# Sample tokens moved from a tail of their own into the second sequence's channel mixers

**Trace summary.** One profiled execution on the slowest core, in us unless ns is written; L12 is line 12 of the kernel. 1 busy time (PEld: TensorE's weight loads), 2 busy tenths in 40 slices (PEclk: granted clock), 3 DMA queues, 4 the chain that ended last, 5 costly groups with the idle time before them and its releaser, 6 DMA issues.

```text
span 2710.9 us, 39038 instructions; the slowest of 8 cores (2685.1 to 2710.9 us)
## 1 busy us (share of the span) xinstructions
PE 2341.5 (86%) x12816; PEld 1206.2 (44%) x12816; DVE 1045.9 (39%) x1519; ACT 1072.8 (40%) x1945; POOL 433.5 (16%) x333
## 2 busy tenths in 40 slices
PE   2796888799999999899998888999999998973445
PEld 1464545444444444443665454444444444432322
DVE  3455665432232332423456654222313314125441
ACT  3453479934133252341554699321312203112111
POOL 1354332010100100102543321100101001000000
PEclk9898999999999999999999999999999999985558
DMA  7498653156585765659576743455656656453326
GB/s 191 79 115 116 123 91 69 43 201 223 184 260 180 244 215 196 229 190 222 138 161 175 144 94 102 156 187 194 220 181 228 205 165 240 159 185 129 121 69 229
DMA packets 83280, 450.69 MB, mean 166 GB/s; under 512 B 10178, under 2 KB 29458, under 8 KB 52658
## 3 DMA queue, kind: packets, MB, share of 16 engines
q1 hardware_dynamic: 74306, 390.36, 45.2%
q0 software_dynamic: 8784, 57.86, 12.9%
HBM read 460.61 MB, written 144.74 MB: 223 GB/s over the span
## 4 chain that ended last, share of the span: by engine, by line
PE 75%; DVE 8%; DMA 6%; issue 5%; ACT 4%; POOL 1%; DVEq 0%; POOLq 0%; SPq 0%; ACTq 0%
PE pbank L941 23%; PE pbank L955 11%; PE pbank L748 9%; PE pbank L889 8%; PE pbank L901 4%; PE pbank L925 4%; DMA pb<-arena 3%; PE pbank L775 3%; PE pbank L815 2%; DMA arena<-wb_b 2%; DVE arena L1539 1%; ACT arena L1195 1%; DVE arena L1425 1%; PE pbank L975 1%; DMA arena<-xp 1%
## 5 line engine op out<-in xcount | busy, mean ns | idle before, releaser
L941 PE MATMUL pbank<-arena 128*128 128x512 bf16 x2816 | 617.0, 381 | 8.4 <-DVE arena L1354 8.4
L941 PEld LDWEIGHTS pbank<-arena 128*128 128x128 bf16 x2816 | 275.6, 98 | 340.5 <-issue 16.9
L748 PE MATMUL pbank<-arena 128*128 128x512 bf16 x1344 | 330.7, 392 | 36.6 <-DVE arena L1354 28.4
L955 PE MATMUL pbank<-arena 128*128 128x512 bf16 x1408 | 305.2, 379 | 0.0
L1451 DVE TENSOR_TENSOR arena<-pbank,arena 128x512 bf16<-128x512 f32 x176 | 121.7, 692 | 468.7 <-PE pbank L941 451.7
L1093 ACT ACTIVATE arena<-arena 128x1024 bf16<-128x1024 f32 (+1 forms) x99 | 104.0, 1050 | 431.8 <-DVE arena L1460 287.8
L1211 ACT ACTIVATE arena<-pbank 128x512 f32<-128x512 f32 x176 | 105.1, 597 | 410.1 <-PE pbank L941 409.9
L1740 POOL TENSOR_TENSOR arena<-arena 128x512 bf16<-128x512 f32 x64 | 80.7, 1264 | 1117.8 <-DVE arena L1435 1117.8
L1170 ACT ACTIVATE arena<-pbank 128x512 bf16<-128x512 f32 (+1 forms) x400 | 235.6, 592 | 49.6 <-PE pbank L825 44.1
L889 PE MATMUL pbank<-arena 128*128 128x512 bf16 x1024 | 231.5, 379 | 0.0
L748 PEld LDWEIGHTS pbank<-arena 128*128 128x128 bf16 x1344 | 133.6, 101 | 186.1 <-issue 64.3
(11 more groups left out here) (150 smaller groups left out, 3021.3 us busy)
## 6 DMA issues: line engine op xcount, KB each, us to landing
arena<-wb_b SPq DMA_DIRECT2D x207, 1024.0 KB, 6.5
arena<-xp SPq DMA_DIRECT2D x64, 512.0 KB, 9.5
sb<-cb SPq DMA_DIRECT2D x32, 1022.0 KB, 9.5
wb_b<-wb POOLq DMA_DIRECT2D x23, 1024.0 KB, 16.2
yp<-arena POOLq DMA_DIRECT2D x32, 512.0 KB, 3.9
arena<-wb_b SPq DMA_DIRECT2D x18, 768.0 KB, 5.5
arena<-cb SPq DMA_DIRECT2D x48, 256.0 KB, 2.9
arena<-wa POOLq DMA_DIRECT2D x10, 1024.0 KB, 14.6
```

The costliest lines, as they stand in the source:

```text
L748: mm = pe.matmul(PB(it["bank"]), w[:, c8, it["c0"]:it["c0"] + 128], hT[:, c8, t * 512:(t + 1) * 512], start=(c8 == 0), stop=(c8 == 7))
L941: mm = pe.matmul(PB(bank), w[:, c8, c0 + (fc % 2) * 128:c0 + (fc % 2 + 1) * 128], h2T[:, c8, :], start=(c8 == 0), stop=(c8 == 7))
L955: mm = pe.matmul(PB(it["bank"]), aT[:, 8 * part + f, j * 128:(j + 1) * 128], w[:, f, :], start=(part == 0 and f == 0), stop=(part == 2 and ...
```

**Starting point.**

| what | value |
|---|---|
| median of 3 runs | 2711.15 us (2708.75 to 2955.39) |
| profiled execution, its own time | 2713.06 us |
| its span, slowest core | 2710.9 us (cores 2685.1 to 2710.9) |
| PE busy | 2341.5 us, 86% |
| DVE, ACT, POOL busy | 1045.9, 1072.8, 433.5 us |
| chain that ended last | PE 75%, DVE 8%, DMA 6%, issue 5%, ACT 4% |
| gate and up matmuls (L941), 128x512 | 2816, 617.0 us busy |
| PE waits in the first 220 us | 40.2 us for the first norms (L1332), 28.4 us for PSUM tiles read by DVE (L1354) |
| clock granted to TensorE, mean of the core | 0.942 |

**Computes.**

```python
def _sample_layer(x, cache_a, caches_b, ...):          # 16 tokens on each core, one position each
    qa, ka, va, qb, kb, vb, gate_a, gate_b = _project(x, pos, norm1_g, w_in)
    oa, _ = _gathered_attention(qa, k_all, v_all, ...)  # 16 heads, 2 key heads, 128 cached rows + the new one
    for gi, (win, dil) in enumerate(((128, 1), (512, 4), (2048, 16))):
        o, lse = _gathered_attention(qb[gi], kg_all, vg_all, dil)   # 4 heads, 128 strided rows + the new one
    ob = _merge_dilated(outs, lses, x.dtype)
    y = _finish(x, oa, ob, gate_a, gate_b, w_pa, w_pb, w_o, norm2_g, w_gu, w_down)

def _finish(...):
    m = gate_a * (oa @ w_pa) + gate_b * (ob @ w_pb)
    x = x + m @ w_o
    gu = _rmsnorm(x, norm2_g) @ w_gu
    return x + (silu(gu[..., :D_FF]) * gu[..., D_FF:]) @ w_down     # D_MODEL 1024, D_FF 2816
```

**Patch.** The tail, its drain of all engines and its second pass over the weights are gone. The sample tokens' work is put between the items of the second sequence's channel mixers. Groups 1 and 2 take the attention: rotary and the new keys in group 1's gu, scores of one token at a time from group 1's dn to group 2's gu, values from there to the end of group 2. Group 3 takes gates, pa, pb, wo, gu and dn, on the prompt's weight slots while these are loaded. Queries go to DRAM as bfloat16 and come back by a DMA that broadcasts one token's row to 128 partitions, where PE did this with a selection matrix. Keys and values are loaded apart, each in a ring of two. Cosine and sine tables are loaded and waited for in four tiles of 512 columns, the staging ring for states has three buffers for two, and the sample projection goes through it too.

```diff
--- before.py
+++ after.py
...
-        self.slots += [("tail", 0, n) for n in ["g0", "g1", "g2", "g3", "pa0", "pa1"] + B_SLOTS[6:]]
...
+                    if last and oc % 2:
+                        self.add("s_gate", 1.8, i=oc // 2, n=self.number[s, g, "g%d" % (oc // 2)], bank=self.ring8())
...
+                if (s, g) == (1, 2):
+                    self.sample_scores((None, 6, None, 7, None, 8, None, 9)[oc])
...
+            if last:
+                for n in range(2):
+                    self.add("s_wo", 1.8, i=n, n=self.number[s, g, "wo%d" % n], bank=self.ring8())
+                self.nid += 1
+                self.add("s_norm", nid=self.nid - 1)
...
+                if s == 1:
+                    self.sample_step(g, fc)
...
+                        if (s, g) == (1, 1) and j == 3:
+                            self.sample_scores(3 * n + part)
+                        if (s, g) == (1, 2) and j % 2:
+                            self.sample_values(banks[4 - 4 * n + self.sv % 4])
...
+                        self.add("s_dn", (1.8, 1.8, 1.4)[part], n=n, part=part, m=m, bank=banks[4 - 4 * n + 3])
...
+        if s == 1:
+            self.nid += 1
+            self.add("s_final", nid=self.nid - 1)
...
+    def sample_scores(self, b):
+        if b is not None:
+            self.add("s_scores", b=b)
+            if b:
+                self.sample_load(b + 1)
+    def sample_values(self, bank):
+        b = self.sv
+        if b == NS:
+            self.add("s_new", 1.2, bank=bank)
+        elif b < NS:
+            self.add("s_values", 1.2, b=b, bank=bank)
+            if b + 2 < NS:
+                self.add("s_loadv", b=b + 2)
+                self.add("s_cast", b=b + 2)
+        self.sv += 1
+    def sample_step(self, g, fc):
+        if g == 1:
+            if fc in (2, 4, 6, 8, 10):
+                self.add("s_rope", i=fc // 2 - 1)
+            if fc == 12:
+                self.add("s_query")
+            if fc == 14:
+                self.add("s_newkey")
+            if fc == 18:
+                self.sample_load(0)
+                self.sample_load(1)
+        if g == 2:
+            if fc % 2 and fc < 12:
+                self.sample_scores(10 + fc // 2)
+            if fc == 10:
+                self.add("s_loadv", b=0)
+                self.add("s_loadv", b=1)
+            if fc == 13:
+                self.add("s_exp")
+                self.add("s_cast", b=0)
+                self.add("s_cast", b=1)
+            if fc >= 16:
+                self.sample_values(self.ring8())
+        if g == 3:
+            if fc == 2:
+                self.add("s_hT", 0.6, bank=self.ring8())
+            for i in ([0, 1] if fc == 3 else [fc // 2] if fc % 2 and fc > 3 else []):
+                self.add("s_gu", 1.8, i=i, n=self.number[1, 3, "gu%d" % i], bank=self.ring8())
     def final_norm(self, s, g):
         for j in range(4):
@@ -485,7 +577,7 @@
         then = 0.0
         clock = 0.0
         US = dict(z=1.73, sz=1.8, r=.22, ks=.5, v=1.73, scores=.43, values=.21, turn=.6, gate=1.73, pa=1.73, pb=.43,
-                  wo=1.73, gu=3.46, dn=1.5)
+                  wo=1.73, gu=3.46, dn=1.5, s_gate=1.8, s_pa=1.8, s_wo=1.8, s_gu=1.8, s_dn=1.7)
         for it in self.items:
             if it["what"] == "begin":
                 phase = ("a", it["s"])
...
-            for e in ("pe", "act", "dve", "pool"):
-                sp.wait_ge(*E.at("stage_" + e, 0))
-            sample()
+            move_caches(len(bulk))
...
+            def s_tokens(lhs, it, kind, free):
+                i, n = it["i"], it["n"]
+                w = weights(n)
+                claim(it["bank"], free, i)
+                for c8 in range(8):
+                    mm = pe.matmul(PB(it["bank"])[0:NS, :], lhs[:, c8, :], w[:, c8, :], start=(c8 == 0),
+                                   stop=(c8 == 7))
+                mm.then_inc(*E.hit(kind, i))
+                w_used[n] = (kind, i)
...
+            def s_values(it):
+                b = it["b"]
+                va, O = S_va[b % 2], PB(it["bank"])
+                claim(it["bank"], "s_o", b)
+                if b == 0:
+                    pe.wait_ge(*E.at("s_exp", 0))
+                    pe.wait_ge(*E.at("s_ones", 1))
+                pe.wait_ge(*E.at("s_va", b))
+                for f in range(2):
+                    pe.matmul(O[:, 8 * f:8 * f + 8], va[:, f, :], S_pt[:, b * 28 + f:b * 28 + 16:2], start=True,
+                              stop=True)
+                for h in range(4):
+                    for g in range(3):
+                        c = b * 28 + 16 + 4 * g + h
+                        mm = pe.matmul(O[:, 16 + h:17 + h], va[:, 2 + 4 * g + h, :], S_pt[:, c:c + 1], start=(g == 0),
+                                       stop=(g == 2))
+                mm.then_inc(*E.hit("s_pv", b))
...
+            def s_cast(it):
+                b = it["b"]
+                act.wait_ge(*E.at("s_v%d" % (b % 2), (b, 3)))
+                act.wait_ge(*E.at("s_pv", b - 2) if b >= 2 else E.at("s_ones", 1))
+                act.copy(S_va[b % 2][:, :, 0:64], S_v[b % 2].rearrange("p (h e) -> p h e", h=14)
+                         ).then_inc(*E.hit("s_va", b))
...
+            def s_scores(it):
+                b = it["b"]
+                q, kv = S_q[b % 2], S_k[b % 2]
+                dve.wait_ge(*E.at("s_k%d" % (b % 2), (b, 5)))
+                dve.wait_ge(*E.at("s_st", b - 1) if b else E.at("s_pn", 0))
+                if b == 0:
+                    dve.wait_ge(*E.at("s_qd", 1))
+                dve.tensor_tensor(S_prod[0].rearrange("p (c f e) -> p c f e", c=8, f=2),
+                                  q[0].rearrange("p (c f e) -> p c f e", c=8, f=2),
+                                  kv[:, 0:128].rearrange("p (f e) -> p f e", f=2)[:, None, :, :].broadcast_to(
+                                      [128, 8, 2, 64]), op=ALU.mult).then_inc(*E.hit("s_prod", (b, 0)))
+                dve.tensor_tensor(S_prod[1], q[1], kv[:, 128:896], op=ALU.mult).then_inc(*E.hit("s_prod", (b, 1)))
+                dve.wait_ge(*E.at("s_prod", (b, 0)))
+                dve.tensor_reduce(S_st[:, 28 * b:28 * b + 16], S_prod[0].rearrange("p (h e) -> p h e", h=16),
+                                  axis=AX.X, op=ALU.add)
+                dve.wait_ge(*E.at("s_prod", (b, 1)))
+                dve.tensor_reduce(S_st[:, 28 * b + 16:28 * b + 28], S_prod[1].rearrange("p (h e) -> p h e", h=12),
+                                  axis=AX.X, op=ALU.add).then_inc(*E.hit("s_st", b))
...
+            def s_load_keys(b):
+                kind = "s_k%d" % (b % 2)
+                if b < 2:
+                    sp.wait_ge(*E.at("s_qd", 1))
+                    sp.wait_ge(*E.at("s_pn", 0))
+                    sp.wait_ge(*E.at("s_vnew", 0))
+                    sp.wait_ge(*E.total("s_newkv"))
+                else:
+                    sp.wait_ge(*E.at("s_st", b - 2))
+                for i in range(4):
+                    src, d = (ca_d, 1) if i == 0 else (cb_d[i - 1], DIL[i - 1])
+                    dst = S_k[b % 2][:, 0:128] if i == 0 else S_k[b % 2][:, 256 * i - 128:256 * i + 128]
+                    sp.dma_start(out=dst, in_=src[b, 0:128 * d:d, 0].rearrange("j h e -> j (h e)")
+                                 ).then_inc(*E.dma(kind, (b, i)))
+                for i, c in enumerate((slice(0, 1024), slice(1024, 1792))):
+                    n = c.stop - c.start
+                    sp.dma_start(out=S_q[b % 2][i], in_=s_qd[b:b + 1, c].broadcast_to([128, n])
+                                 ).then_inc(*E.dma(kind, (b, 4 + i)))
+            def s_load_values(b):
+                if b >= 2:
+                    sp.wait_ge(*E.at("s_va", b - 2))
+                for i in range(4):
+                    src, d = (ca_d, 1) if i == 0 else (cb_d[i - 1], DIL[i - 1])
+                    dst = S_v[b % 2][:, 0:128] if i == 0 else S_v[b % 2][:, 256 * i - 128:256 * i + 128]
+                    sp.dma_start(out=dst, in_=src[b, 0:128 * d:d, 1].rearrange("j h e -> j (h e)")
+                                 ).then_inc(*E.dma("s_v%d" % (b % 2), (b, i)))
...
+                if ("trig", it["s"], t) not in seen:
+                    seen.add(("trig", it["s"], t))
+                    dve.wait_ge(*E.at("trig%d" % t, (it["s"], "sin")))
...
+            def trig(s, t):
+                if s and t == 0:
...
+                c = slice(t * 512, (t + 1) * 512)
+                sp.dma_start(out=cosT[:, c], in_=c_cos[:, c]).then_inc(*E.dma("trig%d" % t, (s, "cos")))
+                sp.dma_start(out=sinT[:, c], in_=c_sin[:, c]).then_inc(*E.dma("trig%d" % t, (s, "sin")))
...
+                if sg >= 3:
+                    dve.wait_ge(*E.at("st%d" % (sg % 3), sg - 3))
```

More of the change, by code:

```diff
@@ L170, in slot @@
         n = self.number[key]
-        self.ask(n + 9 - key[2] if key[1] == "a" and key[2] > 6 else n + 3)
+        if n:
+            self.ask(n + 9 - key[2] if key[1] == "a" and key[2] > 6 else n + 3)
+        else:
+            self.ask(0)
         return n
```

(163 more changed lines are left out.)

602 lines of the change are left out of this document (226 added, 376 removed).

**Outcome.** New time over old: 0.9251, so faster.

The changed kernel took 2520.11 us (median of 5 runs) against 2711.15 us before. In some executions of either kernel four cores show a lower granted clock and the time is longer (here 2802.82 and 2833.67 us), and the ratios leave these out. The ratio is 0.9251, with a 95% interval of 0.9206 to 0.9296; applied to 2711 us that is 2508 us. The slowest core's span is 2518.6 us. First the page of the changed kernel: busy time, and in 40 slices PE's busy share, the granted clock and the DMA share; then the chain that ended last.

A forecast was written before the change was run, and what follows sets the result against it. PE was taken to bound the second sequence's channel mixers, with a half-clock tail behind. 2417 us to the prompt's last matmul + 71 PE work + 14 end + 20 DMA stalls - 8 start = 2514 us, between 2480 and 2570.

The forecast's parts named there:

- The main mechanism: Sample work behind the prompt's last matmul moves into the second sequence's channel mixers: 294 us removed, PE's work done at full clock.
- The end and the tail: Behind the last matmul remain two residual adds, the norms, one more for the sample, and the store: 14 us.
- PE's added work: Second sequence's channel mixers: PE has 71 us more, from 512-column matmuls (43), values (24), transposes and new values (some 4).
- the price of the values: Sixteen sample tokens need 14 weight tiles each, at 105 ns per weight load: 24 us of PE time.
- The stalls by DMA: Second sequence's channel mixers: late weights, keys or values stop PE, DVE and ACT, which walk lists in order: 20 us.
- DVE's 4.3 us of scores a token: DVE gains about 4.3 us a token for scores, which fits in the 7 us between two tokens.
- The 130 GB/s more: Sample keys, queries and values: 22 MB in about 170 us, upon 199 GB/s at DMA share 0.60, close to full.
- The clock in the waits: PE's moved sample work was priced at full clock; the sum had no term for a lower clock.
- The start: Tables by tile and the third staging buffer give back perhaps 8 us of the waits at the start.
- The strongest way to the other side: Full DMA queue: each of 32 late key and value loads holds PE about 7 us, 2734 us; slower had chance 0.01.

**Why the prediction came out right, and where its terms were off.**

The forecast was 2514 us, between 2480 and 2570, and the kernel took 2520.11 us, 2508 by the ratio. The main mechanism is as forecast. That the total came so near is in part luck, as four terms of the sum were off and their errors nearly cancel.

**The main cause.** The kernel before ended in a chain of small steps for 16 tokens: 294 us behind the prompt's last matmul, with PE mostly idle at clock 0.50. The change puts this work between the matmuls of the second sequence's channel mixers, where, in the kernel before, PE was busy for 510.62 of 520 us and DVE for 146 us. Behind the last matmul 17 us are left. That the spreading does it, and not the rewritten attention, was shown by putting the rewritten items behind the prompt again: the kernel then took 0.9823 of the time before, against 0.9251 with them spread. About 155 us of the 203 us are the spreading, together with the single pass over the weights that comes with it. The rest is the rewrite and an earlier start.

**The end and the tail: right.** The step from 294 to 14 us behind the last matmul held; 17.2 us were measured on the slowest core.

**PE's added work: right in kind, too large.** The forecast was 71 us, and about 52 us were measured. The matmuls of 512 columns came nearly as said: 45.5 us at full clock for 200 of them (43 forecast for 196). The step that failed is the price of the values, 14 weight tiles a token at 105 ns, 24 us. The 105 ns are the length of one weight load's record, and loads overlap. From start to start the tiles follow each other at 25 ns (14 in 0.35 us), so the values took 5.6 us. This agrees with the Trainium skill, page "TensorE: Matmul & The Clock Gate", section "Wait — 56ns, not 53.3ns?", which states about 25 ns as the least distance of two small matmuls.

**The stalls by DMA: right mechanism, nearly right in size.** The forecast gave 20 us to PE's waits for late weights, keys or values. In group 2 (numbered from 0), where the attention lies, PE's waits (idle times of over 0.15 us) rose from 1.1 to 23.6 us (medians of the cores), in group 3 from 7.3 to 8.7 us. In group 2's first stretch, its gates and branch projections, PE lost 17.6 us (55.6 against 38.0). With keys and queries loaded for two tokens only this stretch took 39.4 us on every core. With the vector work cut to two of 28 heads, and all loads kept, it still took 52.7 us, and the whole group 214.2 us against 214.6. So late tiles in a list walked in order are the cause, and DVE's 4.3 us of scores a token are nearly free, as forecast: DVE waited 43.5 us for query tiles, once for 11.96 us, and held back gated products that PE needed. With the queries alone left out the stretch took 43.5 us: the broadcast has the larger part, the keys the rest. Late values held PE for 6.6 us more, by way of ACT, while late weights, which the forecast had named first, held it for 0.2 us in this group (slowest core). The forecast reckoned the DMA load from 0.60 and 199 GB/s, the mean of the mixers before; this stretch had 0.78 and 249 GB/s before the change, and 0.94 and 274 GB/s after it. The 130 GB/s more did not come, probably because PE slowed and the same loads took a longer time; that was not tried.

**The clock in the waits: put at nothing.** The forecast gave PE its work back at full clock, and the sum had no term for the clock. In group 2 the granted clock stood at 0.50 (1.2 GHz) for 17.1 us, and for none before; that costs up to 8.5 us. It goes with the waits: after 10 us in which PE was busy for 5.03 us, the mean clock of the next 10 us was 0.83, and with keys and queries left out PE's waits in group 2 fell to 7.6 us and the time at 0.50 to 6.8 us. The growth of groups 2 and 3 is thus accounted for: 52 us of work, 24 us more of waits and up to 8.5 us of clock, against 85 us measured.

**The errors in these terms have opposite signs and nearly cancel:** 71 + 20 = 91 us was forecast for work and stalls, and 85 us were measured. The total is better than its terms.

**The start: right in sign, wrong in cause and half the size.** The forecast gave 8 us to the cosine and sine tables loaded by tile and to the third staging buffer. The first token mixers ended 16.2 us earlier. With the tables waited for as a whole 7.3 us were lost again. The changed kernel also asks for the second to fourth weight slots later, behind the last token tile. With these slots asked for early, as before, 14.6 us were lost, though the tables stayed in tiles and the ring had three buffers: token rows then took 12.6 us to land where they take 6.1 in the changed kernel. The forecast did not name this edit at all. The two losses add up to more than the gain, so the tables by tile pay only with the later weights. In the old order tables and ring together gave 1.6 us, which is no more than kernels with the same start differ by (519.5 to 521.4 us); the ring was not tried by itself. The Trainium skill, page "DMA: Bandwidth & Descriptors", section "Issuing engines are not separate DMA queues", says that transfers of all issuing engines interleave on the same 16 DMA engines; the trace agrees: with 3 MB of weights issued by POOL in the first 30 us, in place of 1 MB, the token rows issued by SP took 12.6 us to land for 6.1 (slowest core of each).

**The strongest way to the other side,** slower, was that each of 32 late loads of keys and values holds PE for about 7 us, for 2734 us. DVE did wait eleven times for queries, but only part of such waiting reached PE: 43.5 us of it on the slowest core, against about 20 us of PE time that came back with keys and queries left out. That the eight PSUM banks take up the rest is an inference and was not tried.

**What to carry to other kernels.**

A chain of small dependent steps behind a long PE-bound phase cost its whole length here, 294 us, and at half clock; put between the items of that phase it cost its matmuls, what its loads held up, and the clock lost in these waits. Price the small matmuls by start-to-start times, not by the length of their records. Put a wait for a DMA in an in-order engine's list only where the load has long landed: cutting that engine's own work gave nothing here (214.2 us against 214.6 for the group), while leaving out the loads gave 20 us. To issue them earlier would be the thing to try; no run here did.

**What the runs showed that had not been expected.**

- Matmuls with one to eight columns and a 128x128 weight tile each follow at 25 ns, though their records say 163 to 168 ns and a weight load's about 100.
- With no late tile in its list, a vector engine busy for 35 of 39 us beside a PE busy for 37.93 held up almost nothing (39.4 us against 38.0).
- In the first 30 us 2 MB more of weights decide the start: the first projection began at 30.23 us with them later and at 44.97 us with them early.
- A broadcast query load of 192 or 256 KB landed after 7.2 us in the median and after up to 15.8 us (25 loads, slowest core). In the worst stretch a 1 MB weight slot took 12.8 us (median of 6), and 6.5 us over the whole kernel before.
- The clock fell where PE waited: 22.5 us more of them in one group of 512 tokens went with 17.1 us at half clock, where there had been none.
